# Rings of six rows for gathered experts, and a head's routing in four parts between the dot products

**Profile.** How to read it: one execution, slowest core, us unless ns; L and a number is a source line. 1 busy time by engine, 2 the same in 40 slices (tenths; PEclk the granted TensorE clock), 3 DMA queues, 4 the chain that set the end, 5 groups by cost and what they waited for, 6 DMA issues and landing times.

```text
span 4460.4 us, 50088 instructions
## 1 busy us (share of the span) xinstructions
PE 2962.0 (66%) x17386; PEld 1272.4 (29%) x17386; DVE 2771.3 (62%) x6333; ACT 968.2 (22%) x2391; POOL 2706.9 (61%) x2762
## 2 busy tenths in 40 slices
PE   7999845656566656665579987466655656665665
PEld 4567521211221211221135663112212212222211
DVE  2526376677677677667526454776776776776673
ACT  2133112122122122222121431121221222222221
POOL 3800047777777777777739001677777777777775
PEclk9998878787877887788789978778788777878778
DMA  6642269999999999999941113999999999999998
GB/s 219 197 134 70 86 256 409 409 409 407 404 408 404 406 404 406 405 406 405 403 139 39 39 31 113 374 409 409 404 408 408 403 406 405 401 408 406 406 403 345
DMA packets 471181, 1450.20 MB, mean 325 GB/s; under 512 B 54165, under 2 KB 131345, under 8 KB 470801
## 3 DMA queue, kind: packets, MB, share of 16 engines
q0 software_dynamic: 368640, 1342.34, 76.0%
q1 hardware_dynamic: 102290, 104.66, 7.3%
HBM read 1443.62 MB, written 3.21 MB: 324 GB/s over the span
## 4 chain that ended last, share of the span: by engine, by line
PE 24%; DMA 22%; DVE 18%; issue 17%; POOL 15%; DVEq 1%; ACT 1%; SPq 1%; POOLq 0%; ACTq 0%
PE ps L561 23%; DMA arena<-in_peer_u,expert_rows 12%; DMA arena<-in_peer_v,expert_rows 10%; DVE arena L1506 8%; POOL arena L536 8%; POOL arena L544 8%; DVE arena L1454 1%; DVE top_indices L1453 1%; DVE arena L1485 1%; DVE arena L1488 1%; DVE chosen_pair L1490 1%; DVE top_values L1456 1%; DVE best_positions L1453 0%; DMA arena<-in_ada_w 0%; DVE top_indices L1458 0%
## 5 line engine op out<-in xcount | busy, mean ns | idle before, releaser
L561 PE MATMUL ps<-arena 64*64 64x512 f32 (+5 forms) x14768 | 2730.3, 679 | 1407.3 <-issue 1170.4
L1506 DVE CUSTOM_DVE_ANT_0 arena<-arena,ps 128x1024 f32<-128x1024 f32 x1280 | 1526.4, 1218 | 890.9 <-DMA arena<-in_peer_u,expert_rows 888.7
L561 PEld LDWEIGHTS ps<-arena 64*64 64x64 f32 (+2 forms) x14768 | 1117.3, 177 | 3005.8 <-issue 2893.7
L536 POOL DMA_INDIRECT arena<-in_peer_u,expert_rows x1280 | 1222.1, 955 | 682.8 <-issue 322.9
L544 POOL DMA_INDIRECT arena<-in_peer_v,expert_rows x1280 | 1211.3, 946 | 412.2 <-issue 353.3
L1219 ACT ACTIVATE arena<-constants,expert_weight 128x64 f32<-128x64 f32 x1280 | 380.3, 339 | 1383.6 <-PE ps L561 1359.9
L522 POOL MEMSET arena<- 128x4224 f32 x2 | 7.2, 3618 | 346.1 <-ACTq L257 346.1
L1334 DVE TENSOR_REDUCE score_max<-ps 128x1 f32<-128x640 f32 (+1 forms) x80 | 57.3, 716 | 205.3 <-PE ps L561 205.0
L515 POOL TENSOR_SCALAR arena<-arena,vec_columns 128x512 f32<-128x512 f32 x120 | 153.4, 1289 | 10.2 <-issue 10.2
L1146 ACT ACTIVATE arena<-ps 128x256 f32<-128x256 f32 x80 | 30.7, 384 | 478.7 <-PE ps L561 465.2
L1159 ACT ACTIVATE expert_gelu<-expert_act 128x16 f32<-128x16 f32 x80 | 17.3, 216 | 445.1 <-DVE expert_act L1506 445.1
(11 more groups left out here) (165 smaller groups left out, 1832.3 us busy)
## 6 DMA issues: line engine op xcount, KB each, us to landing
arena<-in_ada_w SPq DMA_DIRECT2D x40, 1024.0 KB
arena<-in_peer_u,expert_rows POOLq DMA_INDIRECT x1280, 10.6
arena<-in_peer_v,expert_rows POOLq DMA_INDIRECT x1280
arena<-in_w_in SPq DMA_DIRECT2D x32, 512.0 KB, 4.0
arena<-in_ada_w SPq DMA_DIRECT2D x4, 2048.0 KB, 18.5
arena<-in_w_out SPq DMA_DIRECT2D x4, 2048.0 KB, 8.3
arena<-in_peer_wq SPq DMA_DIRECT2D x2, 4096.0 KB, 18.4
peer_modulation<-modulation_rows SPq DMA_DIRECT2D x4, 1536.0 KB, 11.3
```

Of the source, the lines that this page charges most:

```text
L536: pool.indirect_dma_start(UR[:, k % RING, :], None, u_rows, bass.IndirectOffsetOnAxis(ap=rows[:, g % LIVE, k:k + 1], axis=0))\
L561: return pe.matmul(out, lhsT, rhs, start=start, stop=stop)
L1506: dve.tensor_tensor_reduce(out=UR[:, k % RING, :], in0=UR[:, k % RING, :], in1=pair(1), scale=1.0, scalar=0.0, op0=ALU.mult, op1=ALU.add, ...
```

**Old kernel.**

| what | value |
|---|---|
| time, median of three runs | 4471.31 us |
| span of the profiled execution | 4460.4 us |
| PE busy | 2962.0 us (66%) |
| DVE busy | 2771.3 us (62%) |
| POOL busy | 2706.9 us (61%) |
| ACT busy | 968.2 us (22%) |
| queue of the gathers | 1342.34 MB, 76.0% of 16 engines' span |

**Task.**

```python
def peer(h, wq, sub_keys, peer_u, peer_v):
    ...
    def block(xb):                      # 128 tokens
        qry = (xb @ wq).reshape(n, PEER_HEADS, 2, PEER_DKEY // 2)
        s1 = jnp.einsum('nhd,hkd->nhk', qry[:, :, 0], sub_keys[:, 0])
        s2 = jnp.einsum('nhd,hkd->nhk', qry[:, :, 1], sub_keys[:, 1])
        v1, i1 = lax.top_k(s1, PEER_TOPK)
        v2, i2 = lax.top_k(s2, PEER_TOPK)
        cand = (v1[..., :, None] + v2[..., None, :]).reshape(n, PEER_HEADS, PEER_TOPK * PEER_TOPK)
        ...
        sc, pos = lax.top_k(cand, PEER_TOPK)
        idx = jnp.take_along_axis(cidx, pos, axis=-1)
        g = jax.nn.softmax(sc, axis=-1)
        act = jax.nn.gelu(jnp.einsum('nd,nhkd->nhk', xb, peer_u[idx]), approximate=False)
        w = (g * act)
        return jnp.einsum('nhk,nhkd->nd', w, peer_v[idx])
```

**Modification.** Both rings get six blocks. As 16 isn't a multiple of 6, slots and semaphore counts follow a running number of the block over all heads. The routing is cut into four functions, with the same instructions in the same order, which are called ahead of the dot products 8, 10, 12 and 14; before, all of it stood ahead of dot product 8. The calls of the routing outside the loop still do all four parts at once.

```diff
-RING = 8
+RING = 6
...
-                    if n * TOPK + k >= RING:
-                        pool.wait_ge(S["u_free"], n * TOPK + k + 1 - RING)
-                    pool.indirect_dma_start(UR[:, k % RING, :], None, u_rows,
+                    m = n * TOPK + k
+                    if m >= RING:
+                        pool.wait_ge(S["u_free"], m + 1 - RING)
+                    pool.indirect_dma_start(UR[:, m % RING, :], None, u_rows,
...
-                        pe.wait_ge(v_in[k % RING], n * 32 + 16 * (k // RING + 1))
-                        pe.wait_ge(v_in[k % RING + 1], n * 32 + 16 * (k // RING + 1))
-                        pe.wait_ge(S["diag_ready"], n * TOPK + k + 2)
+                        m0 = n * TOPK + k
+                        pe.wait_ge(v_in[m0 % RING], 16 * (m0 // RING + 1))
+                        pe.wait_ge(v_in[(m0 + 1) % RING], 16 * ((m0 + 1) // RING + 1))
+                        pe.wait_ge(S["diag_ready"], m0 + 2)
...
-            def route(l, g):
-
-                n = T * l + g
-                dve.wait_ge(S["sc_now"], n + 1)
-                for s in range(2):
-                    top16(top_v[:, s, :], top_i[:, s, :], SCC[:, s, :], SC2[:, s, :])
+            def route_first(l, g):
+
+                dve.wait_ge(S["sc_now"], T * l + g + 1)
+                top16(top_v[:, 0, :], top_i[:, 0, :], SCC[:, 0, :], SC2[:, 0, :])
+
+            def route_second(l, g):
+                top16(top_v[:, 1, :], top_i[:, 1, :], SCC[:, 1, :], SC2[:, 1, :])
                 dve.drain().then_inc(S["sc_taken"], 1)
+
+            def route_pairs(l, g):
...
                 top16(best[:, :], pos[:, :], CAND, CAND2)
+
+            def route_rows(l, g):
+                n = T * l + g
                 if n:
                     dve.wait_ge(S["exp_done"], n)
...
+            def route(l, g):
+
+                for part in (route_first, route_second, route_pairs, route_rows):
+                    part(l, g)
+
             def head_dots(l, g):
 
                 n = T * l + g
                 for k in range(TOPK):
-                    if k == 8 and g + 2 < T:
-                        route(l, g + 2)
-                    dve.wait_ge(u_in[k % RING], n * 32 + 16 * (k // RING + 1))
...
+                    if g + 2 < T:
+                        if k == 8:
+                            route_first(l, g + 2)
+                        if k == 10:
+                            route_second(l, g + 2)
+                        if k == 12:
+                            route_pairs(l, g + 2)
+                        if k == 14:
+                            route_rows(l, g + 2)
+                    m = n * TOPK + k
+                    dve.wait_ge(u_in[m % RING], 16 * (m // RING + 1))
```

More of the change, by code:

```diff
@@ L533, in gather_u @@
                         pool.wait_ge(S["idx_ready"], n + 1)
-                    if n * TOPK + k >= RING:
-                        pool.wait_ge(S["u_free"], n * TOPK + k + 1 - RING)
-                    pool.indirect_dma_start(UR[:, k % RING, :], None, u_rows,
+                    m = n * TOPK + k
+                    if m >= RING:
+                        pool.wait_ge(S["u_free"], m + 1 - RING)
+                    pool.indirect_dma_start(UR[:, m % RING, :], None, u_rows,
                                             bass.IndirectOffsetOnAxis(ap=rows[:, g % LIVE, k:k + 1], axis=0))\
-                        .then_inc(u_in[k % RING], 16)
+                        .then_inc(u_in[m % RING], 16)
                 def gather_v(g, k):
                     n = T * l + g
-                    if n * TOPK + k >= RING:
-                        pool.wait_ge(S["v_free"], n * TOPK + k + 1 - RING)
-                    pool.indirect_dma_start(VR[:, k % RING, :], None, v_rows,
+                    m = n * TOPK + k
+                    if m >= RING:
+                        pool.wait_ge(S["v_free"], m + 1 - RING)
+                    pool.indirect_dma_start(VR[:, m % RING, :], None, v_rows,
                                             bass.IndirectOffsetOnAxis(ap=rows[:, g % LIVE, k:k + 1], axis=0))\
-                        .then_inc(v_in[k % RING], 16)
+                        .then_inc(v_in[m % RING], 16)
                 for k in range(TOPK):
@@ L926, in peer @@
                                     m = mm(PS[dst, 4 * turn + cc, :], DG[src, (k + turn) % DIAGS, :],
-                                           VR[src, (k + turn) % RING, c], h == 0 and k == 0,
+                                           VR[src, (m0 + turn) % RING, c], h == 0 and k == 0,
                                            turn == 1 and h == HEADS - 1 and k == TOPK - 2)
@@ L1502, in head_dots @@
                 for k in range(TOPK):
-                    if k == 8 and g + 2 < T:
-                        route(l, g + 2)
-                    dve.wait_ge(u_in[k % RING], n * 32 + 16 * (k // RING + 1))
-                    dve.tensor_tensor_reduce(out=UR[:, k % RING, :], in0=UR[:, k % RING, :], in1=pair(1),
+                    if g + 2 < T:
[7 more added lines that the diff above has]
+                            route_rows(l, g + 2)
+                    m = n * TOPK + k
+                    dve.wait_ge(u_in[m % RING], 16 * (m // RING + 1))
+                    dve.tensor_tensor_reduce(out=UR[:, m % RING, :], in0=UR[:, m % RING, :], in1=pair(1),
                                              scale=1.0, scalar=0.0, op0=ALU.mult, op1=ALU.add,
```

**Forecast.** Transfers were taken to bound the expert stage, about 3,310 of 4,471 us. With at best 33 us back from dips and some 24 us lost to late V gathers, it predicted 4,495 us, range 4,455 to 4,570.

**Outcome.** The edit cost 3.6% of the run time.

The kernel after the change took 4640.41 us (median of four runs, 4603.31 to 4642.39) against 4469.35 us before on the same chip: a ratio of 1.036 with a 95% interval of 1.0307 to 1.0413 (the two medians alone stand 1.038 apart). By the medians that is 171 us, or 2.14 us for each of the 80 heads, and slower than the predicted range.

The account below looks back on a forecast made before the run.

Parts of the forecast that it names:

- what bounds the stage: Expert stage: transfers bound it near 405 GB/s, about 41.3 us a head; no bytes removed, at best 33 us back.
- the hold: ScalarE, waiting for late routing before diagonal 13: matmul pair some 5 us late, third V gather at 1620.5, not 1614.45.
- the price of the hold: Expert stage, transfer queue: nearly empty when the late V gather is issued; 0 to 0.7 us lost per head, 24 us overall.
- the waits at the U ring: GpSimd's waits for dot products, 50 us of the millisecond: may shrink, but are covered by about eight queued blocks.
- The way to the slower side: Expert-stage transfers: queue runs dry by 0.9 us at each head, about 4,540 us; chance of slower by over 1% 0.34.

**Why the prediction was wrong.**

**The main cause.** The change made the kernel 3.6% slower because two of its parts meet. The last part of the routing now stands behind dot product 13; ScalarE, which takes the exponential of those scores ahead of diagonal 13, waits for it some 10 us a head (in the millisecond from 1000 to 2000 us, 239.1 us in 24 waits; 21.9 in 18 before). The diagonal, the pair of matmuls and its V blocks come late with it, and a ring of six V blocks has no spare ones, so GpSimd can't issue the next V gathers (it waits 83.9 us for TensorE in that millisecond, 11.5 before) and the transfers run low: 387 GB/s instead of 405. With the exponential moved behind the diagonals and nothing else, the kernel took 4472.32 us, ratio 1.0015 to the kernel before; with eight V blocks and six U blocks instead 4456.4 us, ratio 1.0.

**Right: what bounds the stage.** The prediction said that the expert stage is bound by its gathers and that no bytes go away, so the upside is small. The loss is a lower rate of the same bytes: 16.78 MB a head at 387 instead of 405 GB/s, 1.9 us more a head, gives about 155 of the 171 us. (At 405 GB/s a head takes 41.4 us; the prediction's 41.3 is 0.1 us short, which changes nothing.)

**Right: the hold.** The prediction saw that the exponential would hold diagonal 13 and a pair of matmuls about 5 us, and that the third V gather of the next head would wait for it. In a head of the profile after, the rows were written at 1651.52 us, and the pair began at 1652.44 after a wait of 6.21 us for its diagonal, 9.45 us behind the pair ahead of it (1642.99); in the kernel before two pairs began 5.1 us apart (1606.38 and 1611.47), so the hold is about 4.4 us. The third V gather was issued at 1656.39 after a wait of 3.43 us. That is 5.61 us behind the V gather ahead of it (1650.78) instead of 2.49 (1611.96 to 1614.45 before): 3.1 us late, and not the 6 us of the prediction (1620.5 for 1614.45).

**Wrong: the price of the hold.** The step that failed is "the queue is nearly empty by then, but only nearly: I estimate 0 to 0.7 us lost per head". It was 2.14 us a head. The estimate counted only time in which nothing would move, and took a queue that isn't quite empty for as good as a full one; transfers that run, but slowly, it put at nothing. The traces show both kinds of loss. In one head GpSimd issued again at 1613.51 us, 1.2 us before the last U row of the queue was used, so the queue was nearly empty as predicted, and yet the transfers all but stopped for about 3 us. In the next they never stopped, but ran mostly at 300 to 390 GB/s for ten microseconds: GpSimd issued a gather every 1.24 us (0.94 busy, 0.30 between), hardly faster than the 1.28 us in which one moves at 409 GB/s, so a lost lead comes back by only about 0.04 us a gather.

Over all heads the slow transfers are the larger part. The rate of the millisecond from 1000 to 2000 us, read in slices of 0.5 us and held against 409 GB/s, loses 14.0 us in slices under 200 GB/s (none before the change), 20.1 us in slices of 200 to 300 (1.4 before) and 22.6 us in slices of 300 to 390 (9.5 before). With some 23 heads in it, transfers that all but stop cost about 0.6 us a head, inside the 0 to 0.7 us of the prediction, and slow ones about 1.3 us more.

A U gather issued at 1657.63 us was used at 1663.15, 5.5 us later. The Trainium skill, "DMA: Bandwidth & Descriptors", section "Anatomy of one DMA — SWDGE (gpsimd) path", fits one DMA issued from GpSimd as a fixed 2.0 us or so plus its bytes at 436 GB/s, which for 0.524 MB is an estimate of 3.2 us. This trace has 5.5 us with other gathers in flight, and the measurement decides.

**Right for this change, but not in general: the waits at the U ring.** The prediction said that GpSimd's waits for dot products might shrink, and that they were covered by the transfers in the queue. They shrank from 50.0 to 9.2 us in the millisecond, and with the four parts and eight blocks in both rings the kernel took 4449.74 us, ratio 0.9969 (0.9923 to 1.0015): no gain that can be told from none. Six U blocks do not cover them by themselves. With rings of six and the routing in one piece they grew to 76.8 us and the kernel took 4568.3 us, 2.2% slower (1.5 to 2.9%); with eight U blocks put back beside six V blocks it took 4477.35 us. So the four parts took away a price that six U blocks would have had, and brought in the larger one at the V ring.

**The way to the slower side.** The prediction named one, a queue that runs dry by 0.9 us a head, 4,540 us, and gave 0.34 to slower by over 1%. It was the right place and a part of the mechanism, at less than half of the size: the queue does run dry, but most of the loss falls in transfers that go on slowly.

What stays open: why the transfers run slowly in a stretch in which they never stop. The DMA engines' busy share (the time that their packets took, over 16 engines' time) reads 1.00 in the millisecond after the change and 1.02 before, so the profile doesn't show them as idle, and no run here tells a short queue from another cause. Open too is what TensorE's clock adds. The mean granted clock was 0.792 after the change and 0.823 before, but with rings of eight and the same hold it was 0.822, so the lower mean comes with the lost rate and not with the hold alone. Whether the hold would cost less if the held pair, at 3.75 us, were as short as the shortest pairs before (1.95 us) was not tried.

**What to carry to other kernels.**

When a producer's work is moved later, look for every instruction of an in-order engine that waits for it, and at what stands behind that instruction: here an exponential that nobody needed for a whole head held a diagonal that was needed at once. Ring depth and the longest hold must be judged together: as ratios to the kernel before, six V blocks were enough with the routing in one piece (1.0036), and late routing was harmless with eight (0.9969), but the two together cost 3.2% (1.032). When the issuing engine is only a few per cent faster than the transfers, count the time in which a lost lead comes back, and not just the gap: here a U gather issued just behind the gap was used 5.5 us later, and one issued ten microseconds on, at 1667.56 us, still only 6.3 us later.

**What the runs showed of the hardware.**

Gathers that never stop can still move fewer bytes per second for a while: after GpSimd's wait of 3.43 us the rate stayed mostly between 300 and 390 GB/s for ten microseconds, with gathers issued every 1.24 us, against 409 GB/s in the full stretches. U rows gathered there were used 5.5 to 6.3 us after their issue, against 9.6 us in the kernel before (issued at 1613.20, used at 1622.76). That the short queue is the reason is likely, but not shown by a run of its own. The busy share of the DMA engines hardly tells the two apart (1.00 at 387 GB/s, 1.02 at 405), so it is the rate that has to be read. When the queue ran out, the rate faded over more than a microsecond (273, 96, 68, 55, 14 GB/s in slices of 0.3 us) before it came to nothing.
